# Moving VectorE's place and bias sums, the first two ranks' fetches and the last expert's scatter in a one-core hybrid layer

**Trace summary.** One profiled execution on the slowest core, in us unless ns is written; L12 is line 12 of the kernel. 1 busy time (PEld: TensorE's weight loads), 2 busy tenths in 40 slices (PEclk: granted clock), 3 DMA queues, 4 the chain that ended last, 5 costly groups with the idle time before them and its releaser, 6 DMA issues.

```text
span 2131.5 us, 27230 instructions
## 1 busy us (share of the span) xinstructions
PE 2047.4 (96%) x9549; PEld 1635.8 (77%) x9549; DVE 1572.9 (74%) x1514; ACT 1265.3 (59%) x1320; POOL 325.1 (15%) x210
## 2 busy tenths in 40 slices
PE   6999999999999999979999999999999999999993
PEld 5888887777777788857787878787878787878782
DVE  4233335466766644379999999999999999999986
ACT  4344343355555542327777777777777777777772
POOL 0000000030321300011121212111212121212141
PEclk9999999899999999979999999999999999999996
DMA  6542222212220382449999999999999999999994
GB/s 227 173 151 79 88 84 94 100 60 80 78 80 15 122 297 79 163 150 336 368 367 366 364 364 365 372 358 372 365 359 365 367 373 366 373 365 371 363 390 151
DMA packets 241099, 530.87 MB, mean 249 GB/s; under 512 B 16687, under 2 KB 28271, under 8 KB 240976
## 3 DMA queue, kind: packets, MB, share of 16 engines
q1 hardware_dynamic: 227184, 498.19, 65.1%
q0 software_dynamic: 12944, 29.38, 3.7%
q10 hardware_dynamic: 912, 2.49, 0.3%
HBM read 508.61 MB, written 38.70 MB: 257 GB/s over the span
## 4 chain that ended last, share of the span: by engine, by line
PE 87%; DVE 6%; ACT 2%; DMA 2%; issue 2%; SPq 0%; POOL 0%; POOLq 0%; DVEq 0%; ACTq 0%
PE bank L612 25%; PE bank L614 25%; PE bank L613 24%; DVE arena L1075 1%; PE bank L1375 1%; PE bank L2122 1%; PE bank L2148 1%; PE bank L2141 1%; PE bank L1513 1%; PE bank L1486 1%; DVE wlo L599 1%; ACT whi L594 1%; DMA t_plain<-in_w_dram 1%; PE bank L1361 1%; DVE arena L1998 1%
## 5 line engine op out<-in xcount | busy, mean ns | idle before, releaser
L599 DVE TENSOR_TENSOR wlo<-raw,whi 128x2048 fp32r<-128x2048 f32 x316 | 722.8, 2300 | 193.4 <-ACT whi L594 184.8
L594 ACT ACTIVATE whi<-raw 128x2048 fp32r<-128x2048 f32 x316 | 602.8, 1912 | 74.0 <-PE bank L614 58.4
L612 PE MATMUL bank<-whi,t_hi 128*128 128x512 f32 x1312 | 523.5, 399 | 4.8 <-issue 2.4
L614 PE MATMUL bank<-whi,t_lo 128*128 128x512 f32 x1312 | 513.0, 391 | 0.0
L613 PE MATMUL bank<-wlo,t_hi 128*128 128x512 f32 x1312 | 512.9, 391 | 0.0
L599 DVE TENSOR_TENSOR wlo<-t_plain,whi 128x2048 fp32r<-128x2048 f32 x128 | 292.9, 2289 | 57.4 <-ACT whi L594 57.3
L612 PEld LDWEIGHTS bank<-whi,t_hi 128*128 128x128 f32 x1312 | 254.8, 194 | 65.7 <-issue 16.1
L594 ACT ACTIVATE whi<-t_plain 128x2048 fp32r<-128x2048 f32 x128 | 245.6, 1920 | 97.4 <-PE bank L614 93.0
L614 PEld LDWEIGHTS bank<-whi,t_lo 128*128 128x128 f32 x1312 | 254.6, 194 | 49.6
L613 PEld LDWEIGHTS bank<-wlo,t_hi 128*128 128x128 f32 x1312 | 255.1, 194 | 47.4 <-issue 1.0
L612 PE MATMUL bank<-t_hi,whi 128*128 128x512 f32 x608 | 246.2, 405 | 2.4 <-DVE t_lo L980 1.9
(11 more groups left out here) (303 smaller groups left out, 2290.9 us busy)
## 6 DMA issues: line engine op xcount, KB each, us to landing
raw<-in_w_dram SPq DMA_DIRECT2D x256, 1024.0 KB, 6.6
t_plain<-in_w_dram SPq DMA_DIRECT2D x128, 1024.0 KB, 7.0
raw<-in_w_in_dram SPq DMA_DIRECT2D x42, 1024.0 KB, 5.2
y_d<-cst SPq DMA_DIRECT2D x4, 2048.0 KB, 11.8
raw<-in_w_branch_ssm_dram SPq DMA_DIRECT2D x8, 1024.0 KB, 12.1
raw<-in_w_in_dram SPq DMA_DIRECT2D x8, 512.0 KB, 5.3
yt_d<-arena SPq DMA_DIRECT2D x16, 256.0 KB, 2.2
arena<-yt_d SPq DMA_DIRECT2D x4, 1024.0 KB, 9.7
```

Source lines behind the costliest of these rows:

```text
L594: nc.scalar.activation(whi[:, g.slot], landing[g.raw], ACT.Copy).then_inc(hi_done, 1)
L599: nc.vector.tensor_tensor(wlo[:, g.slot], landing[g.raw], whi[:, g.slot].bitcast(F32), ALU.subtract).then_inc(lo_done, 1)
L612: nc.tensor.matmul(ps, a_hi, b_hi, start=start, stop=False)
L614: return nc.tensor.matmul(ps, a_lo, b_hi, start=False, stop=stop)
```

**Old kernel.**

| what | value |
|---|---|
| time, median of 3 runs | 2135.6 us (2134.22 to 2138.02) |
| profiled execution: its time, its span | 2133.42 us, 2131.5 us |
| busy share PE, PEld, DVE, ACT, POOL | 96%, 77%, 74%, 59%, 15% |
| mean granted TensorE clock | 0.977 |
| share of PE in the chain that ended last | 87% |
| granted clock from 963 to 968 us | 0.55 |
| VectorE's `wlo` and ScalarE's `whi` of one granule | 2.3 us, 1.9 us |
| turn of the second step (PE L2148) starts | 962.67 us |
| last expert's scatter starts, last fetch starts | 2106.12 us, 2113.34 us |
| last fetch has landed | 2118.97 us |

**Task.**

```python
def moe_ffn(h, router_w, router_b, w1, b1, w2, b2):
    logits = (tok @ router_w + router_b).astype(jnp.float32)
    top_val, top_idx = lax.top_k(logits, TOP_K)
    weights = jax.nn.softmax(top_val, axis=-1)
...
    def expert_block(args):
        xb, e = args
        hid = xb @ w1[e] + b1[e]
        return clamped_swiglu(hid) @ w2[e] + b2[e]
...
    y = ybuf[dest] * sw[:, None].astype(ybuf.dtype)
    out = jax.ops.segment_sum(y, stok, num_segments=t_n)

def reference(...):
        x = x + hybrid_mixer(...)
        h = rmsnorm(x, norm_ffn[l])
        x = x + moe_ffn(h, ...)
    return rmsnorm(x, norm_final)
```

**Patch.** Five things move. (1) The arithmetic on places that needs no addresses (`places`) stands ahead of the wait for the first table; its scratch buffer is another one. (2) The bias sums are cut into two pairs: one ahead of the wait for the other tables, one ahead of the first gate, with `slots`, the rest of the place arithmetic. (3) In the first step the split of granule 4 stands inside the gate, on ScalarE ahead of the sigmoid. (4) VectorE adds ranks 0, 1 and 2 only after it has split the last granule. (5) GpSimd scatters expert 30's rows, waits until ScalarE has split all but two of the granules, fetches ranks 0 and 1, scatters the last expert's rows, and fetches ranks 2 and 3.

```diff
--- before.py
+++ after.py
@@ -155,7 +155,7 @@
         addr = route(TT * TOPK)
         place = route(TT * TOPK)
         wk_by_rank = route(NPASS, TT * TOPK)
-        spare = hotr.rearrange("p a b -> p (a b)")
+        spare = h2t[:, 7]
         above = spare[:, 0:64].rearrange("p (a b) -> p a b", b=TOPK)
         at_place = spare[:, 64:128].rearrange("p (a b) -> p a b", b=TT * TOPK)
         wk_at = spare[:, 128:384].rearrange("p (a b) -> p a b", b=TOPK)
@@ -1678,11 +1678,12 @@
                             .then_inc(comb_in[j % 8], 16)
 
                 pool.wait_ge(flag_ready, 2)
+                scatter(passes, NE, passes * NE + NE)
+                pool.wait_ge(hi_done, step_granules(3, passes, None, True)[0].n - 1)
                 collect(0)
                 collect(1)
-                scatter(passes, NE, passes * NE + NE)
+                scatter(passes, NE + 1, passes * NE + NE + 1)
                 collect(2)
-                scatter(passes, NE + 1, passes * NE + NE + 1)
                 collect(3)
 
             over_passes(pool, run)
@@ -1772,8 +1773,8 @@
                 bias_half(passes * NE, 0, 0)
                 bias_half(passes * NE, 0, 1)
                 rows_hi(passes * NE)
+                split_hi(act, g[4])
                 sigmoid(base)
-                split_hi(act, g[4])
                 split_hi(act, g[5])
                 turn_hi(base, 0)
 
@@ -1911,6 +1912,22 @@
                                         bc(rk[:, 2, js], [(1, half), (0, P)]), ALU.is_equal)
                 named_hot(of_first[:, js], 0, js).then_inc(pick_ready, 1)
 
+            def places():
+
+                for b in range(NPASS):
+                    link(nc.vector.scalar_tensor_tensor(out=wk_by_rank[:, b], in0=rk[:, 1], scalar=float(b),
+                                                        in1=wk.rearrange("p t k -> p (t k)"), op0=ALU.is_equal,
+                                                        op1=ALU.mult))
+                link(nc.vector.tensor_tensor(above, bc(ixf, [(TOPK, TT), (1, TOPK), (0, TOPK)]),
+                                             bc(ixf, [(TOPK, TT), (0, TOPK), (1, TOPK)]), ALU.is_gt))
+                link(nc.vector.tensor_reduce(place, above, AX.X, ALU.add))
+                link(nc.vector.tensor_tensor(at_place, bc(place, [(0, TOPK), (1, TT * TOPK)]),
+                                             bc(iota, [(1, TOPK), (0, TT * TOPK)]), ALU.is_equal))
+                link(nc.vector.tensor_tensor(wk_at, bc(wk_by_rank, [(TT * TOPK, NPASS), (0, TOPK), (1, TT * TOPK)]),
+                                             bc(at_place, [(0, NPASS), (TT * TOPK, TOPK), (1, TT * TOPK)]), ALU.mult))
+                link(nc.vector.tensor_reduce(wk_pass, wk_at, AX.X, ALU.add))
+
+            places()
             dve.wait_ge(table_psum, 3)
             sums = bank[:, 3, 0:NPASS * NE].rearrange("p (b e) -> p b e", b=NPASS)
             nc.vector.tensor_scalar(table[:, 0], sums[:, 0], float(SEQ), None, ALU.add).then_inc(table_ready, 1)
@@ -1936,30 +1953,18 @@
                 link(nc.vector.tensor_reduce(longest[:, 0:1], bank[:, 2, 0:NE], AX.X, ALU.max))
                 nc.vector.tensor_copy(flag_i, longest[:, 0:1]).then_inc(flag_ready, 1)
 
-            def b2_terms():
-
-                dve.wait_ge(b2_copied, 2)
-                for t in range(TT):
+            def b2_terms(half):
+
+                dve.wait_ge(b2_copied, half + 1)
+                for t in (2 * half, 2 * half + 1):
                     nc.vector.tensor_tensor(resid[:, t], resid[:, t], b2_sum[t], ALU.add)
 
-            def place_rows():
+            def slots():
 
                 link(nc.vector.tensor_tensor(addr, addr, rk[:, 2], ALU.add))
-                for b in range(NPASS):
-                    link(nc.vector.scalar_tensor_tensor(out=wk_by_rank[:, b], in0=rk[:, 1], scalar=float(b),
-                                                        in1=wk.rearrange("p t k -> p (t k)"), op0=ALU.is_equal,
-                                                        op1=ALU.mult))
-                link(nc.vector.tensor_tensor(above, bc(ixf, [(TOPK, TT), (1, TOPK), (0, TOPK)]),
-                                             bc(ixf, [(TOPK, TT), (0, TOPK), (1, TOPK)]), ALU.is_gt))
-                link(nc.vector.tensor_reduce(place, above, AX.X, ALU.add))
-                link(nc.vector.tensor_tensor(at_place, bc(place, [(0, TOPK), (1, TT * TOPK)]),
-                                             bc(iota, [(1, TOPK), (0, TT * TOPK)]), ALU.is_equal))
                 link(nc.vector.tensor_tensor(above, bc(addr, [(0, TOPK), (1, TT * TOPK)]), at_place, ALU.mult))
                 link(nc.vector.tensor_reduce(place, above, AX.X, ALU.add))
                 nc.vector.tensor_copy(slot_i, place)
-                link(nc.vector.tensor_tensor(wk_at, bc(wk_by_rank, [(TT * TOPK, NPASS), (0, TOPK), (1, TT * TOPK)]),
-                                             bc(at_place, [(0, NPASS), (TT * TOPK, TOPK), (1, TT * TOPK)]), ALU.mult))
-                link(nc.vector.tensor_reduce(wk_pass, wk_at, AX.X, ALU.add))
                 nc.vector.memset(eps_col, EPS).then_inc(flag_ready, 1)
 
             def gate(n, c, between=None):
@@ -2005,18 +2010,17 @@
                     for i in range(4):
                         split_lo(dve, g[i])
                 if not later(passes):
+                    b2_terms(0)
                     row_numbers()
                 rows_lo(passes * NE)
                 if not later(passes):
                     split_lo(dve, g[2])
                     split_lo(dve, g[3])
-                gate(base, 0)
-                split_lo(dve, g[4])
+                    slots()
+                    b2_terms(1)
+                gate(base, 0, g[4])
                 split_lo(dve, g[5])
                 turn_lo(base, 0)
-                if not later(passes):
-                    b2_terms()
-                    place_rows()
 
                 def body(e, c, last):
                     n = e * 4 + base + c
@@ -2031,8 +2035,9 @@
                         turn_lo(n + 1, (c + 1) % 2)
                     if c == 1 and not last:
                         rows_lo(e + passes * NE + 1)
-                    if last and c != 2:
-                        collected(passes, min(c, 2))
+                    if last and c == 3:
+                        for k in range(TOPK - 1):
+                            collected(passes, k)
 
                 expert_loop(dve, body, passes)
                 collected(passes, TOPK - 1)
```

**Effect.** New time over old: 0.9947, so faster.

The changed kernel takes 2125.51 us (median of 5 runs, 2121.36 to 2127.36) against 2135.6 us before. The ratio is 0.9947, 95% interval 0.9935 to 0.9959: 0.5% faster, 10.1 us by the medians. The profiled execution took 2127.36 us with a span of 2125.6 us, 5.9 us under that of before, so this pair of traces shows less than the runs do.

A forecast was written before the change was run, and what follows sets the result against it. TensorE, 96% busy, was taken to bound the kernel, with VectorE setting the pace around the change. Start 9.2 us and end 5.0 us summed to 14.2 us off 2135.6, so 2121.5 us, between 2117 and 2127.

The forecast's parts named there:

- the start: Start of the expert stage: TensorE's 7.3 us wait and 2 us of low clock go; gain 9.2 us.
- the end: Last gates, scatter and fetches: rows ready 7.5 us earlier, 2.5 us given back by more fetches; gain 5.0 us.
- The moved work fits into VectorE's waits: Start of expert stage: places and bias sums fill waits of 3.48, 2.84 and 3.29 us, delaying the first gate perhaps 0.1 us.
- TensorE's 7.3 us wait: Start of expert stage: TensorE waits 7.3 us for the second step's gate behind VectorE's bias sums and places; it goes.
- the stretch at the low clock behind the old wait: Behind the 7.3 us wait: about ten matmuls at 0.43 instead of 0.23 us, clock 0.55; 2 us go.
- TensorE's two waits go and a new one of about 2.6 us comes: Last gates: 8.3 us of waits for early sums go; splits of the third output granule leave about 2.6 us.
- rows ready 7.5 us earlier: End of the kernel: with less waiting and less time at the low clock, the last expert's rows come 7.5 us earlier.
- Four more fetches behind the scatter cost 2.5 us net: Behind the last scatter: eight fetches, not four, 1.26 us apart; 5.0 us more, hiding the scatter's 2.48 us landing.
- The late fetch of ranks 0 and 1 costs nothing: Near the end: this fetch starts near 2078 us and lands before VectorE is free near 2094 us; no cost.
- The strongest way to a slower kernel: Start: moved sums overrun, no gain; end: eight fetches hold the pool engine 2.65 us each; about 2142 us, slower with 0.03.

The follow-up runs named there:

- the start part of the change alone: Changed kernel with the pool engine's order at the end as before, so only the start of the expert stage changes: 2125.2 us, ratio 0.9958 to the kernel before.
- the end part alone: Kernel before with only the new order of fetches and scatters on the pool engine and the later sums on VectorE: 2134.52 us, ratio 0.9996.

**Why the prediction was right in direction and too large in size.**

The prediction said 2121.5 us, 14.2 us gained; the kernel takes 2125.5 us, 10.1 us gained, inside the stated range of 2117 to 2127 us. It came out near because the start, put at 9.2 us, was right; the end, put at 5.0 us, gave 0.5 us in the traces (6.6 gained, 6.0 given back), and its mechanism was incomplete. The main cause of the gain is that VectorE's bias sums and place arithmetic no longer stand between the low part of the first step's turned rows and the gate of the second step. With the start part of the change alone the kernel took 2125.2 us, a ratio of 0.9958 to the kernel before (0.9944 to 0.9971), 9.0 us. With the end part alone it took 2134.5 us, ratio 0.9996 (0.9987 to 1.0005): nothing that can be measured. (2135.6 less 14.2 is 2121.4; the forecast rounded.)

**The moved work fits into VectorE's waits: right.** Three waits of 3.48, 2.84 and 3.29 us took it up and 1.16, 0.56 and 1.06 us of them are left. The last 1.06 us are owed to a low clock under TensorE's product (0.50 from 936 to 944 us). With the start part alone, at a clock near that of before, 0.16 us was left, and in a run in which that product had a clock of 0.85 and then 1.00 VectorE's moved work overran the wait: the first gate started at 946.40 us, 1.77 us behind the product's last matmul at 944.63 us, where 0.42 us were enough before. TensorE still had no wait for either gate, as the slack took up the 1.35 us. What the work had cost was also what it was said to cost, TensorE's 7.3 us wait. It is a sum over a slack: with the bias sums put back alone (4.54 us) TensorE waited 2.95 us, with the place arithmetic put back alone (3.46 us) 1.89 us, each within 0.12 us of its length less 1.47 us of slack; both together less one slack give 6.5 us of the 7.3. The rest goes with the split of the fifth granule, which before stood behind the first gate and now stands inside it: the low part of the first step's turned rows started 7.55 us behind the hidden product's last matmul before (950.91 less 943.36) and 6.78 us in both of these runs, and 6.53 and 0.77 make 7.30 us. No run had that reordering alone.

**The start gains 9.2 us: right for the start part alone, 8.0 us in the profile of the full change.** The forecast was the 7.3 us wait and 2 us of low clock behind it, less 0.1 us. By the traces the stretch from the second table's matmuls to the third expert's rows fell by 9.2 us with the start part alone and by 8.0 us with everything. The two differ in the clock under the first product, not in the order of work; before it was 0.97 from 940 to 944 us. The stretches of the changed kernel's profile and then of the kernel with the start part alone, with the granted clock third from the end, show it:

```profile
940.00:944.00 4.00, 4.00 (x11) 3.07 (x10) 3.93 (x5) 0.00 (x0) 0.00 (x0) 0.50 0.39 124
```

```profile
940.00:944.00 4.00, 4.00 (x19) 3.13 (x18) 3.73 (x9) 3.02 (x2) 0.00 (x0) 1.00 0.94 331
```

At 0.50, which is 1.2 GHz, 11 matmuls start in 4 us, at 1.00, which is 2.4 GHz, 19. The prediction also said that the stretch at the low clock behind the old wait would go: from 964 to 968 us the clock was 0.56 before and is 1.00 now, and the step there takes 9.54 us instead of 11.86.

**At the end TensorE's two waits go and a new one of about 2.6 us comes, rows ready 7.5 us earlier: right, a little large.** The new waits are 2.2 and 1.9 us, and the rows come 6.6 us earlier. The prediction had no term for the second of them, the last output product, which waits for the last granule's split and then begins at the low clock: 4.6 us from 2087.53 us to the copy, against 3.0 us before (from 2101.28 us); from 2088 to 2092 us the granted clock was 0.60, and from 2100 to 2104 us before it was 0.91. When the clock falls is not settled by the order of work: with the third rank's fetch put back ahead of the scatter it was 0.59 from 2080 to 2084 us, ahead of the wait for the split, that wait was 0.3 us instead of 1.9, the last product ran fast, and the rows came 8.2 us earlier than before.

**Four more fetches behind the scatter cost 2.5 us net: this step failed; they cost 6.0 us.** The forecast was four fetches at 1.26 us each, 5.0 us, less the 2.48 us in which the scatter lands. From the copy of the last rows to the last sum it took 14.70 us before and 20.73 us after, so nearly all of the 6.6 us is given back. The 1.26 us between fetches was read where VectorE is idle. Here they run beside VectorE's sums of ranks 0 to 2 (the rows of each token's first three experts), which the same change has moved there. VectorE's and then the pool engine's timeline of the changed kernel:

```profile
2103.07 1.28 DVE L2003 SCALAR_TENSOR_TENSOR arena<-arena 128x1024 f32<-128x1024 f32 x1 [0.77 <-DMA arena<-y_d,arena]
2105.00 3.92 DVE L2003 SCALAR_TENSOR_TENSOR arena<-arena 128x1024 f32<-128x1024 f32 x3 [0.65 <-DMA arena<-y_d,arena]
```

```profile
2100.58 0.94 POOL L1677 DMA_INDIRECT arena<-y_d,arena  x1 [0.30 <-issue]
...
2103.42 1.74 POOL L1677 DMA_INDIRECT t_plain<-y_d,arena  x1 [0.30 <-issue]
```

The fetch of 2100.58 us began with VectorE idle and took 0.94 us. That of 2103.42 us began inside a sum that ended at 2104.35 us, and ended 0.81 us behind it: it was held. The scatter and the fetches up to the last one's start lose 3.4 us so, 13.4 instead of 10.0 us. With VectorE's sums of these ranks cut to one column, which leaves the rest of them out of the output, all of this went, and the last sum started 2.3 us sooner behind the rows. The Trainium skill, SBUF — State Buffer, section "Who interferes with whom", says that a VectorE instruction with two SBUF inputs contends with a GpSimd instruction that reads SBUF, that the lock on the ports they share is exclusive, and that the order of issue decides who blocks. The trace agrees for the held fetches. In the other order it shows no block on either side: the fetch of 2079.53 us began 0.19 us ahead of a split on VectorE and took its 0.94 us, and the split took the 2.29 us that it takes anyway; the next fetch began inside that split and was held. The same section tells of a probe in which `tensor_tensor` did not stall a DMA; here such a split held this fetch to 2.05 us, and the measurement decides. VectorE's and then the pool engine's lines:

```profile
2079.72 2.29 DVE L599 TENSOR_TENSOR wlo<-t_plain,whi 128x2048 fp32r<-128x2048 f32 x1 [0.72 <-ACT whi L594]
```

```profile
2079.53 0.94 POOL L1677 DMA_INDIRECT t_plain<-y_d,arena  x1 [0.30 <-issue]
2080.77 2.05 POOL L1677 DMA_INDIRECT t_plain<-y_d,arena  x1 [0.30 <-issue]
```

The other 3.7 us of the 6.0 are the four fetches themselves. With nothing holding the issues, the last fetch started 10.0 us behind the scatter against 7.2 us before, 2.8 us more and close to the forecast 2.5, and its rows took 6.6 us to the sum against 5.65 us, with the DMA engines 0.94 to 0.95 busy; this 1.0 us the forecast did not have. Order alone did not bring this part back: with the third rank's fetch put back ahead of the scatter the kernel took 2123.7 us, ratio 0.9949 (0.9936 to 0.9963), which the runs can't tell from the full change. The fetch had to wait for VectorE's first sum to free a buffer and then held up the scatter, which took 6.03 us of waiting to land; by the trace at most 1.8 us came back. What had made the old order cheap was that rank 2 had been fetched from 2083.39 us on, 22.7 us ahead of the scatter, and that was owed to the early sums of ranks 0 and 1 that cost TensorE 8.3 us. The end trades one for the other.

**The late fetch of ranks 0 and 1 costs nothing: right.** It was put at 2078 us, with VectorE free near 2094 us; it starts at 2071.30 us, and VectorE's sums from 2087.30 us on have no wait ahead of them. Both are some 7 us earlier, and the distance is the same.

**The strongest way to a slower kernel**, moved sums that overrun their waits and eight fetches of 2.65 us each, 2142 us, was half right in its mechanism: fetches held beside VectorE's work do occur, but the longest behind the scatter took 2.04 us and three took 0.94, and the start's gain was there. It also left out the 0.30 us between two issues, which would have made it about 2 us more. That the forecast named the holding here and yet priced its own sum without it is the same miss as above.

**What to carry to other kernels.**

Look for the engine whose queue feeds the bound engine, list its own waits just ahead, and move into them whatever does not need what they wait for; what a moved piece gives back is its length less the slack, and the slack is counted once for all pieces. A wait of TensorE can cost more than its length: 2.95 us of waiting was followed by a step 2.8 us longer at the low clock, 1.89 us of waiting by none. A transfer's issue time measured beside an idle VectorE does not hold beside a busy one, so when a change moves both the issues and VectorE's work to the same stretch, price the issues with the operations that will run there. And moving a consumer later frees its buffers later: follow the fetch that waits for those buffers before counting the gain.

**What the runs showed of the hardware.**

- The pool engine's indirect transfers (0.94 us each) are held to the end of a VectorE operation with two SBUF operands that had begun before them, then take 0.8 to 0.9 us more. One that began 0.19 us ahead of such an operation took its 0.94 us, and the operation its usual 2.29 us.
- The clock under the same product behind the same idle time differs from execution to execution. From 936 to 944 us it was 0.50 and 0.50 in the changed kernel and 0.85 and 1.00 in the one with the third rank first, whose instructions up to there are the same and start within 0.01 us (932.21 and 932.20 us for the second table). Its stretch to the third expert's rows is 63.67 us against 66.14: 2.5 us of difference with no cause in the order of work. At the end the same two traces differ by 1.6 us from the last turn to the copy. The Trainium skill, TensorE: Matmul & The Clock Gate, section "What's actually happening", says that the low clock is the default and that activity releases it; these traces agree, as the clock rises from 0.50 (940 to 944 us) to 1.00 (from 948 us on) in the back to back matmuls of the changed kernel.
- Eight fetches of 512 KB in a row keep the DMA engines 0.93 to 0.97 busy at 327 to 352 GB/s from 2100 to 2108 us. With none of them held they are issued 1.24 to 1.26 us apart, the engines are 0.94 to 0.95 busy at 327 to 357 GB/s, and the last fetch's rows take 6.6 us to the sum instead of 5.5.
